# Earlier step tables for group 0 and another place for the bias rows in a hybrid decoder step

## The chip, the cores and the metric

The kernel runs on the 8 cores of one Trainium2 chip, one launch, without traffic between the cores. The metric is the device time in microseconds of the slowest core; lower is better. The engines are called here as in the profile: PE (TensorE) with its weight loads PEld, DVE (VectorE), ACT (ScalarE), POOL (GpSimd) and SP, which issues most transfers.

## What is computed

One inference step of a decoder with two layers, for a prompt of 512 tokens and for 8 samples of one token. Layer 0 mixes tokens with a state space scan, layer 1 with a gated MLP over chunks of 128 positions; each is followed by a squared-ReLU MLP. Cut to what the change touches:

```python
# layer 0, mamba2_mixer (h is the normed input)
proj = h @ w_in                                    # z, x, B, C and the step sizes dt_raw
xbc_act = silu(conv_b + causal conv of 4 taps over x, B, C)
dt = softplus(dt_raw + dt_bias); a = dt * -exp(a_log)
y, h_final = ssd_scan(x, dt, A, B, C, h0)          # uses decays exp(cumsum(a)) inside chunks of 128
y = (y + x * d_skip) * silu(z); y = y * rsqrt(mean(y*y per group) + eps) * norm_g
out = y @ w_out
# layer 1, chunk_mlp_mixer
gz = gelu(h @ w_in + b_in)                         # 4096 columns: u (2048) and v (2048)
v = rmsnorm(gz[..., 2048:], v_g)                   # v_g: the 2048 norm weights
s = (causal 128x128 matrix per group) @ v + b_s
out = (u * s) @ w_out
```

Everything is float32 in and out. The kernel forms a float32 product as three products of rounded parts: high by high, high by low and low by high.

## The kernel before

Each core handles 128 tokens of its own and the tokens ahead of them that its scan needs, 512 in all; four cores take the prompt, four the samples. The weights come as 120 blocks of 128 x 2048 numbers, 1 MB each, in the order of their use. A block lands in one of eleven raw buffers; ACT rounds it into a high half (line 1021), DVE subtracts that from the raw block into a low half (line 1296; three of them, and half of block 0, are POOL's, lines 501 and 529), and PE then uses both. SP sends for a block when its buffer is free. On ACT and on DVE the function `prepare` makes halves of blocks up to a given number, and `prepare_next` makes the next one. Every engine runs its own list in a fixed order written out by hand; semaphores order the engines among each other.

**The scan layer.** Eight groups (g = 0 to 7) follow each other. For each, PE forms five projection units (B, C, two of x, z; `project`, its products at line 591 in the helper `three`), and between them the scan of the group before it: `scan_1` (decays, transposes, C by B), `scan_2` (line 725, the states), `scan_3` and `scan_4`. For each unit ACT makes the first tap of the convolution (`tap0`, line 1080), DVE the three others (`taps`, lines 1367 to 1382). In group 0 alone the step sizes are made: `time_steps` and `decay_sums` on PE, `softplus` and `decay_exps` (lines 1061 to 1064) on ACT, `step_biased` and `step_sums` on DVE, and last three small tables on DVE (lines 1513, 1515 and 1517) that `scan_inputs` (lines 1398 to 1404) reads in the next group. ACT's first tap of group 1 (its `tap0(1, 0)`) waits for all three, since its output lies over their inputs. Line 1404 makes the last operand of `scan_2`. In DVE's loop group 0 makes the low halves of blocks 3, 4 and 5 ahead of the three tables; block 4 feeds x of group 1, block 5 its z.

On POOL, `mask_a` (line 507) multiplies the mask by the step decays, once for each part; group 1's waits for the transposes of `scan_1` of group 0.

**The gated MLP layer.** Blocks 64 to 87. `gelu_columns` forms 512 columns of u or v from two blocks (v0 to v3, then u0 to u3: blocks 64 to 77 and 80, 81); at the end of such a bank `bias_columns` (line 930) adds the bias by one more product. Its weights are rows of `root_parts`: the root of each token's mean square, in a high and a low part; its moving operand holds the bias in a high and a low part. High by high, high by low and low by high are three rows, at partitions 64, 65 and 96 of the tiles yT_hi and yT_lo (`B_ROWS` within the slice `BIASES`, 33 partitions). ACT then takes the gelu of the bank (line 1240). `vg_rows` (line 940) copies the norm weights of v to all partitions, by four products of two rows of ones with two rows of weights. In the order of PE these visits are: v0 and v1 together, v2, v3, the norm weights, u0, u1, u2, u3. The product of line 964 makes the roots ahead of the first of them; ACT copies it (line 1232). `mix` (line 952) applies the position matrices, `rows_to_features` (line 888) transposes.

The rows are put in place by `bias_rows` on POOL after the scan layer: two memsets (line 561), then eight small transfers (lines 568 and 570).

Of the kernel before, what the change touches and what calls it, by code (L numbers as in the profile page):

```python
# [14 lines left out]
F32 = mybir.dt.float32  # L15
F32R = mybir.dt.float32r
# [4 lines left out]
P = 128  # L21
# [8 lines left out]
GROUPS = 8  # L30
# [8 lines left out]
EPS = 1e-5  # L39
CORES = 8  # L40
LANES = (32, 64)
B_ROWS = (0, 1, 32)
BIASES = slice(64, 97)
PROMPT_CORES = (0, 2, 4, 6)
SAMPLE_CORES = (1, 3, 5, 7)

# [113 lines left out]
def program(nc):  # L160
# [25 lines left out]
    with ctx:  # L186
        def sb(name, shape, dt=F32):
            return ctx.enter_context(nc.sbuf_tensor(name, shape, dt))

        def sem(name):  # L190
            return ctx.enter_context(nc.semaphore(name))
# [6 lines left out]
        yT_hi = sb("yT_hi", [P, 2 * GROUPS, CH], F32R)  # L198
        yT_lo = sb("yT_lo", [P, 2 * GROUPS, CH], F32R)
# [2 lines left out]
        mask = sb("mask_sb", [P, P])  # L202
        ident = sb("ident", [P, P])
        ones = sb("ones", [P, P])
        eps = sb("eps", [P, 1])
        ss = sb("ss", [P, 16])
        root = sb("root", [P, 16])
# [2 lines left out]
        root_parts = sb("root_parts", [P, P], F32R)  # L210
# [97 lines left out]
        gated = a_tokm  # L308

        b_cols, b_hi, b_lo = (conv_rows.rearrange("p a b -> p (a b)")[:, 48 * i:48 * i + 48] for i in range(3))  # L310
        b_parts = [part.rearrange("p k t -> p (k t)")[BIASES, :] for part in (yT_hi, yT_lo)]
        vg_parts = yT_hi.rearrange("p k t -> p (k t)")[0:2, :]
        y_tile = u_act.rearrange("p a b -> p (a b)").unsqueeze(1)

        hT_hi = h_hi[:, 0:2, :].rearrange("p a t -> p (a t)").rearrange("p (k t) -> p k t", t=CH)
# [2 lines left out]
        ps = ctx.enter_context(nc.psum_tensor("ps", [P, 8, 512], F32))  # L318
# [8 lines left out]
        def gelu_bank(kind, i):  # L327
            return UP + (i if kind == "v" else i % 2)

        def aT(src, c):  # L330
# [10 lines left out]
        made, eps_made, selected, cleared = sem("made"), sem("eps_made"), sem("selected"), sem("cleared")  # L341
# [30 lines left out]
        b_cleared, b_hi_done, b_lo_done, b_placed = sem("b_cleared"), sem("b_hi_done"), sem("b_lo_done"), sem("b_placed")  # L372
        wmix_done, gelu_done, vss_done, vsum_done, vroot_done, vr_done, v_done = (
            sem("wmix_done"), sem("gelu_done"), sem("vss_done"), sem("vsum_done"), sem("vroot_done"),
            sem("vr_done"), sem("v_done"))
        biased, vg_mm = sem("biased"), sem("vg_mm")
        diag_done, row_mm, rows_done = sem("diag_done"), sem("row_mm"), sem("rows_done")
        mix_mm, v_stored, y_done, y_stored = (
            sem("mix_mm"), sem("v_stored"), [sem("y_done0"), sem("y_done1")], sem("y_stored"))
# [118 lines left out]
        def _(pool):  # L498
# [13 lines left out]
            nc.gpsimd.memset(ident[:, :], 1.0).then_inc(made, 1)  # L512
            nc.gpsimd.memset(later[:, :], 1.0).then_inc(made, 1)
            nc.gpsimd.memset(ones[:, :], 1.0).then_inc(made, 1)
            pool.wait_ge(made, 3)
            nc.gpsimd.affine_select(out=ident[:, :], in_=ident[:, :], compare_op=ALU.is_equal, fill=0.0, base=0,
                                    pattern=[[-1, P]], channel_multiplier=1).then_inc(selected, 1)
# [1 line left out]
                                    pattern=[[-1, P]], channel_multiplier=1).then_inc(selected, 1)  # L519
            nc.gpsimd.memset(w_dt2[:, :, 2 * HEADS:P].bitcast(F32), 0.0).then_inc(cleared, 1)  # L520
            pool.dma_start(bmix[:, :], bmix_in).then_inc(mix_landed, 16)

            pool.wait_ge(dtw_landed, 16)
            nc.gpsimd.tensor_copy(w_dt2[:, :, 0:HEADS], w_dt[:, :, :]).then_inc(wdt_hi_done, 1)
# [32 lines left out]
            def bias_rows():  # L557

                pool.wait_ge(o_done, W_OUT)
                for i in range(2):  # L560
                    nc.gpsimd.memset(b_parts[i].bitcast(F32), 0.0).then_inc(b_cleared, 1)
                pool.wait_ge(b_cleared, 2)
                pool.wait_ge(b_hi_done, 1)
                pool.wait_ge(b_lo_done, 1)
                for i in range(2):
                    parts = slice(P // 2 * (1 - i), P // 2 * (2 - i))
                    for row, src in zip(B_ROWS, (b_hi, b_lo, b_hi)):
                        pool.dma_start(b_parts[i].bitcast(F32)[row:row + 1, :], src[parts, 0:32]).then_inc(b_placed, 16)
                for i, src in enumerate((b_hi, b_lo)):
                    pool.dma_start(vg_parts.bitcast(F32)[i:i + 1, :], src[:, 32:48]).then_inc(b_placed, 16)  # L570

            pool.wait_ge(pool_lo_done, 1)
            bias_rows()
# [13 lines left out]
        def _(pe):  # L587
# [14 lines left out]
            for c in range(NC):  # L602
                pe.wait_ge(xn_done, c + 1)
                for k in range(KT):
# [5 lines left out]
                    mm = pe.transpose(ps[:, k, c * CH:(c + 1) * CH], x_early[:, c, k * P:(k + 1) * P], ident[:, :])  # L610
# [313 lines left out]
            def bias_columns(kind, i):  # L924

                half = 0 if kind == "v" else 1
                pe.wait_ge(b_placed, 16 * (2 * len(B_ROWS) + 2))
                pe.wait_ge(rows_done, 2)

                pe.matmul(ps[:, gelu_bank(kind, i), :], root_parts[BIASES, :], b_parts[half][:, 512 * i:512 * i + 512],  # L930
                          start=False, stop=True).then_inc(biased, 1)

            def vg_bank(i):
                return (ACC, ACC + 1, UP + 2, UP + 3)[i]

            def vg_rows():

                pe.wait_ge(gelu_done, 4)
                for i in range(4):
                    mm = pe.matmul(ps[:, vg_bank(i), :], ones[0:2, :].bitcast(F32R), vg_parts[:, 512 * i:512 * i + 512],  # L940
                                   start=True, stop=True)
                mm.then_inc(vg_mm, 1)

# [342 lines left out]
        def _(dve):  # L1286
# [183 lines left out]
            def prepare_next():  # L1470
                prepare(split[0])
# [11 lines left out]
            for g in range(GROUPS):  # L1483
                taps(g, 0)
                if g:
                    scan_inputs(g - 1)
                    scan_decays(g - 1)
                if g > 1:
                    norm_y(g - 2)
                c_sum(g)  # L1490
                taps(g, 1)
                if g > 1:
                    y_low(g - 2)
                if g == 0:
                    step_biased()
                    step_sums()
                taps(g, 2)
                if g:
                    add_earlier(g - 1)
                prepare_next()  # L1500
                if g in O_AT:
                    add_out(g)
                    prepare_next()
                taps(g, 3)
                if g:
                    gate_y(g - 1)
                    states(g - 1)
                prepare_next()
                if g < GROUPS - 1:
                    prepare_next()  # L1510
                if g == 0:
                    dve.wait_ge(dt_exp, 3)
                    nc.vector.tensor_tensor(dt_e[:, 0:NC - 1, :], dt_t[:, 0:NC - 1, :], e_suf[:, 0:NC - 1, :], ALU.mult)\
                      .then_inc(dt_end, 1)
                    nc.vector.tensor_copy(dt_e[:, NC - 1, :], dt_t[:, NC - 1, :]).then_inc(dt_end, 1)

                    nc.vector.tensor_scalar(e_sel[:, 0, :], e_suf[:, NC - 1, :], sel[:, 0, 0:1], sel[:, 0, 1:2],
                                            ALU.mult, ALU.add).then_inc(dt_end, 1)


            prepare(o_block(3, 1))
# [71 lines left out]
            prepare(B_CM + 4)  # L1593

            dve.wait_ge(rows_done, 1)
            row = slice(BIASES.stop - 1, BIASES.stop)
            nc.vector.tensor_tensor(root_parts[row, :], ps[row, MIX + 1, 2 * P:3 * P], root_parts[row, :].bitcast(F32), ALU.subtract)\
              .then_inc(rows_done, 1)
            dve.wait_ge(wmix_landed, 16)
# [166 lines left out]
```

## Time and profile before

| | us |
|---|---|
| median of 3 runs (lowest, highest) | 545.54 (544.84, 546.19) |
| the profiled execution | 545.65 |
| its span, slowest core (core 1) | 543.9 |
| spans of the 8 cores | 541.8 to 543.9 |
| busy: PE, PEld, DVE, ACT, POOL | 521.1, 430.7, 448.1, 396.4, 58.5 |

The span goes from the first to the last instruction of a core; the time of an execution is a little longer. Times in the rows below are microseconds from the start of the span of core 1. PE's products overlap, and their ends are modelled: the distance between the starts of two products tells more than their durations. Where a row ends in square brackets, the engine stood idle so long before it, and the name behind the arrow ended that; "issue" stands for time in which the profile shows nothing that was waited for.

### The profile page before, as it was taken

What the parts mean: (1) busy time and instruction counts of PE and PEld (TensorE: products, weight loads), DVE (VectorE), ACT (ScalarE), POOL (GpSimd) and SP (SyncE); (2) the same over time, 40 slices, a digit from 0 to 9 for tenths busy, and PEclk for the clock granted to TensorE, in tenths of its full rate; (3) what the DMA queues carried; (4) which work ended last, traced back from release to release, by engine and by line L of the source; (5) the groups of instructions that cost most, each with busy time, mean ns of one, the idle gap of its engine ahead of it and who ended that gap; (6) DMA issues with size and microseconds to landing.
All of it is one profiled execution on the core that took longest, in us unless ns stands there. A gap on an engine that the chain in (4) does not pass through costs nothing.

```text
span 543.9 us, 7215 instructions; the slowest of 8 cores (541.8 to 543.9 us)
## 1 busy us (share of the span) xinstructions
PE 521.1 (96%) x2700; PEld 430.7 (79%) x2700; DVE 448.1 (82%) x556; ACT 396.4 (73%) x454; POOL 58.5 (11%) x66
## 2 busy tenths in 40 slices
PE   3899899999999999999889999999999999999995
PEld 2688788888888888888667888887778787888884
DVE  2767899898989998889678888878898869988874
ACT  5658468585857586768579888779986679878882
POOL 1201201010101020201343000021000030000000
PEclk9999999999999999999999999999999999999998
DMA  7996334343455373718898999999999999999941
GB/s 202 325 340 213 139 117 155 116 156 117 154 178 172 122 225 146 245 40 295 233 314 260 340 342 345 338 345 326 337 342 342 354 341 344 327 343 342 346 167 39
DMA packets 21507, 134.97 MB, mean 248 GB/s; under 512 B 3072, under 2 KB 3904, under 8 KB 6240
## 3 DMA queue, kind: packets, MB, share of 16 engines
q1 hardware_dynamic: 19584, 129.53, 70.7%
q0 software_dynamic: 1888, 4.98, 2.8%
q8 instruction: 22, 0.36, 0.3%
q14 instruction: 13, 0.11, 0.1%
HBM read 131.65 MB, written 2.79 MB: 247 GB/s over the span
## 4 chain that ended last, share of the span: by engine, by line
PE 78%; DVE 7%; ACT 6%; DMA 4%; issue 2%; SPq 2%; POOL 0%; ACTq 0%; DVEq 0%
PE ps L591 65%; DMA w_raw<-w_blocks 3%; DVE w_lo L1296 3%; ACT w_hi L1021 2%; PE ps L725 2%; PE ps L716 2%; PE ps L688 1%; PE ps L888 1%; DVE arena L1376 1%; DMA conv_rows<-vg 1%; ACT h L1021 1%; PE ps L744 1%; SPq L475 1%; PE ps L747 1%; PE ps L952 1%
## 5 line engine op out<-in xcount | busy, mean ns | idle before, releaser
L1296 DVE TENSOR_TENSOR w_lo<-w_raw,w_hi 128x2048 fp32r<-128x2048 f32 (+1 forms) x81 | 183.0, 2280 | 32.7 <-ACT w_hi L1021 32.3
L591 PE MATMUL ps<-w_hi,h 128*128 128x512 f32 (+1 forms) x656 | 198.5, 376 | 1.7 <-DVE h L1571 0.9
L1021 ACT ACTIVATE w_hi<-w_raw 128x2048 fp32r<-128x2048 f32 (+1 forms) x82 | 154.2, 1895 | 8.9 <-PE ps L591 4.7
L591 PEld LDWEIGHTS ps<-w_hi,h 128*128 128x128 f32 x656 | 119.6, 188 | 25.7 <-issue 2.2
L591 PE MATMUL ps<-w_lo,h 128*128 128x512 f32 (+1 forms) x328 | 121.2, 370 | 0.0
L591 PE MATMUL ps<-h,w_hi 128*128 128x512 f32 x368 | 115.0, 394 | 0.0
L591 PEld LDWEIGHTS ps<-h,w_hi 128*128 128x128 f32 x368 | 68.0, 188 | 13.5
L591 PE MATMUL ps<-h,w_lo 128*128 128x512 f32 x184 | 71.7, 390 | 0.0
L591 PEld LDWEIGHTS ps<-w_lo,h 128*128 128x128 f32 x328 | 61.9, 189 | 9.4
L591 PE MATMUL ps<-h 128*128 128x512 f32 x264 | 65.0, 393 | 1.5 <-DVE h L1296 1.4
L591 PEld LDWEIGHTS ps<-h 128*128 128x128 f32 x264 | 49.1, 188 | 13.3 <-DVE h L1296 2.2
L1376 DVE SCALAR_TENSOR_TENSOR arena<-ps,feat_sb,arena 128x511 f32<-128x511 f32 (+2 forms) x72 | 53.7, 746 | 1.7
L1296 DVE TENSOR_TENSOR h<-w_raw,h 128x2048 fp32r<-128x2048 f32 x21 | 48.1, 2289 | 5.7 <-ACT h L1021 5.7
L591 PEld LDWEIGHTS ps<-h,w_lo 128*128 128x128 f32 x184 | 34.5, 188 | 7.4
L1021 ACT ACTIVATE h<-w_raw 128x2048 fp32r<-128x2048 f32 x21 | 40.0, 1907 | 0.4 <-PE ps L591 0.4
L1080 ACT ACTIVATE arena<-ps,feat_sb 128x512 f32<-128x512 f32 x24 | 18.6, 775 | 25.5 <-PE ps L591 21.0
L1021 ACT ACTIVATE w_hi<-arena 128x2048 fp32r<-128x2048 f32 x14 | 26.7, 1911 | 3.8 <-PE ps L591 3.8
L1296 DVE TENSOR_TENSOR w_lo<-arena,w_hi 128x2048 fp32r<-128x2048 f32 x12 | 27.3, 2288 | 1.6 <-ACT w_hi L1021 1.5
L1199 ACT ACTIVATE h<-ps 128x512 fp32r<-128x512 f32 x20 | 12.0, 598 | 18.3 <-PE ps L888 18.3
L1154 ACT ACTIVATE arena<-ps 128x256 f32<-128x256 f32 x8 | 3.1, 384 | 25.0 <-PE ps L591 25.0
L1571 DVE TENSOR_TENSOR h<-ps,h 128x512 fp32r<-128x512 f32 x20 | 13.7, 687 | 6.4 <-ACT h L1199 6.4
L540 POOL DMA_DIRECT2D arena<-hstate x8 | 4.6, 575 | 133.6 <-DVE arena L1432 133.6
(217 smaller groups left out, 670.6 us busy)
## 6 DMA issues: line engine op xcount, KB each, us to landing
w_raw<-w_blocks SPq DMA_DIRECT2D x102, 1024.0 KB, 11.8
arena<-w_blocks SPq DMA_DIRECT2D x17, 1024.0 KB, 10.6
arena<-hstate POOLq DMA_DIRECT2D x8, 256.0 KB, 3.1
st_out<-arena POOLq DMA_DIRECT2D x8, 256.0 KB, 3.0
arena<-x_in SPq DMA_DIRECT2D x3, 512.0 KB, 6.5
w_raw<-w_blocks SPq DMA_DIRECT2D x2, 512.0 KB, 11.7
x<-x_in SPq DMA_DIRECT2D x1, 512.0 KB, 8.9
arena<-wmix POOLq DMA_DIRECT2D x1, 512.0 KB, 10.4
```

What stands on the lines that cost most here:

```text
L475: sp.dma_start(dst, src).then_inc(const_landed, 16)
L591: mm = pe.matmul(out, left[a], right[b], start=first and n == 0, stop=last and n == 2)
L688: pe.matmul(ps[:, bank, 0:2 * (TS - t0)].rearrange("p (a t) -> p a t", a=2), w[0][:, k, P:2 * P], h[:, :, k, t0:TS], start=k == 0, stop=False)
L716: mm = pe.transpose(ps[:, bank, c * CH:(c + 1) * CH], a[:, n, c * CH:(c + 1) * CH], ident[:, :])
L725: pe.matmul(ps[:, B_BTR, GD:2 * GD], b_tok[:, c, :], xdt[:, c, :], start=c == 0, stop=c == NC - 2)
L744: pe.matmul(ps[rows_, B_Y, c0:c0 + CH], xdt[:, NC - 1, cols], decay[:, hl, :], start=True, stop=False)
L1021: nc.scalar.activation(high(b)[:, cols], raw(b)[:, cols], ACT.Copy).then_inc(hi_done, 1)
L1080: nc.scalar.activation(act_tile(g, i), src, ACT.Identity, bias=feat[:, c0 + 4:c0 + 5], scale=feat[:, c0 + 3:c0 + 4]).then_inc(tap0_done, 1)
L1199: nc.scalar.activation(aT(h_hi, j), ps[:, TR + j % 2, :].rearrange("p (k t) -> p k t", t=CH), ACT.Copy)\
L1296: nc.vector.tensor_tensor(low(b)[:, cols], raw(b)[:, cols], high(b)[:, cols].bitcast(F32), ALU.subtract).then_inc(lo_done, 1)
L1376: nc.vector.scalar_tensor_tensor(out=dst, in0=src, scalar=feat[:, c0 + tap:c0 + tap + 1], in1=dst, op0=ALU.mult, op1=ALU.add).then_inc(tap ...
L1571: nc.vector.tensor_tensor(aT(h_lo, j), ps[:, TR + j % 2, :].rearrange("p (k t) -> p k t", t=CH), aT(h_hi, j).bitcast(F32), ALU.subtract).t ...
```

## The change

Three edits. On DVE, in group 0, the low half of block 5 is made after the three step tables and not ahead of them. The three bias rows lie at partitions 0, 32 and 64, and line 930 takes partitions 0 to 64 of both operands, 65 rows. The two rows of norm weights lie at partitions 96 and 97, and line 940 takes all 128 partitions: its weights are a new tile, `vg_pick`, with ones in these two rows and zeros elsewhere. For that POOL fills `vg_pick` at the start with a memset ahead of the one wait for the first three and a second memset of two rows behind the transfer of `bmix`, with waits; `bias_rows` clears all 128 partitions of both tiles in place of 33; and PE waits for `vg_pick` ahead of line 940. DVE makes the low part of the root at partition 64 in place of 96 (line 1597).

```diff
--- before.py
+++ after.py
@@ -39,8 +39,8 @@
 EPS = 1e-5
 CORES = 8
 LANES = (32, 64)
-B_ROWS = (0, 1, 32)
-BIASES = slice(64, 97)
+B_ROWS = (0, 32, 64)
+VG_ROW = 96
 PROMPT_CORES = (0, 2, 4, 6)
 SAMPLE_CORES = (1, 3, 5, 7)
 
@@ -202,6 +202,7 @@
         mask = sb("mask_sb", [P, P])
         ident = sb("ident", [P, P])
         ones = sb("ones", [P, P])
+        vg_pick = sb("vg_pick", [P, P])
         eps = sb("eps", [P, 1])
         ss = sb("ss", [P, 16])
         root = sb("root", [P, 16])
@@ -308,8 +309,8 @@
         gated = a_tokm
 
         b_cols, b_hi, b_lo = (conv_rows.rearrange("p a b -> p (a b)")[:, 48 * i:48 * i + 48] for i in range(3))
-        b_parts = [part.rearrange("p k t -> p (k t)")[BIASES, :] for part in (yT_hi, yT_lo)]
-        vg_parts = yT_hi.rearrange("p k t -> p (k t)")[0:2, :]
+        b_parts = [part.rearrange("p k t -> p (k t)") for part in (yT_hi, yT_lo)]
+        vg_parts = yT_hi.rearrange("p k t -> p (k t)")
         y_tile = u_act.rearrange("p a b -> p (a b)").unsqueeze(1)
 
         hT_hi = h_hi[:, 0:2, :].rearrange("p a t -> p (a t)").rearrange("p (k t) -> p k t", t=CH)
@@ -373,7 +374,7 @@
         wmix_done, gelu_done, vss_done, vsum_done, vroot_done, vr_done, v_done = (
             sem("wmix_done"), sem("gelu_done"), sem("vss_done"), sem("vsum_done"), sem("vroot_done"),
             sem("vr_done"), sem("v_done"))
-        biased, vg_mm = sem("biased"), sem("vg_mm")
+        biased, vg_mm, pick_made = sem("biased"), sem("vg_mm"), sem("pick_made")
         diag_done, row_mm, rows_done = sem("diag_done"), sem("row_mm"), sem("rows_done")
         mix_mm, v_stored, y_done, y_stored = (
             sem("mix_mm"), sem("v_stored"), [sem("y_done0"), sem("y_done1")], sem("y_stored"))
@@ -512,6 +513,7 @@
             nc.gpsimd.memset(ident[:, :], 1.0).then_inc(made, 1)
             nc.gpsimd.memset(later[:, :], 1.0).then_inc(made, 1)
             nc.gpsimd.memset(ones[:, :], 1.0).then_inc(made, 1)
+            nc.gpsimd.memset(vg_pick[:, :], 0.0).then_inc(pick_made, 1)
             pool.wait_ge(made, 3)
             nc.gpsimd.affine_select(out=ident[:, :], in_=ident[:, :], compare_op=ALU.is_equal, fill=0.0, base=0,
                                     pattern=[[-1, P]], channel_multiplier=1).then_inc(selected, 1)
@@ -519,6 +521,10 @@
                                     pattern=[[-1, P]], channel_multiplier=1).then_inc(selected, 1)
             nc.gpsimd.memset(w_dt2[:, :, 2 * HEADS:P].bitcast(F32), 0.0).then_inc(cleared, 1)
             pool.dma_start(bmix[:, :], bmix_in).then_inc(mix_landed, 16)
+            pool.wait_ge(pick_made, 1)
+            pool.wait_ge(cleared, 1)
+            nc.gpsimd.memset(vg_pick[VG_ROW:VG_ROW + 2, :], 1.0).then_inc(pick_made, 1)
+            pool.wait_ge(pick_made, 2)
 
             pool.wait_ge(dtw_landed, 16)
             nc.gpsimd.tensor_copy(w_dt2[:, :, 0:HEADS], w_dt[:, :, :]).then_inc(wdt_hi_done, 1)
@@ -567,7 +573,7 @@
                     for row, src in zip(B_ROWS, (b_hi, b_lo, b_hi)):
                         pool.dma_start(b_parts[i].bitcast(F32)[row:row + 1, :], src[parts, 0:32]).then_inc(b_placed, 16)
                 for i, src in enumerate((b_hi, b_lo)):
-                    pool.dma_start(vg_parts.bitcast(F32)[i:i + 1, :], src[:, 32:48]).then_inc(b_placed, 16)
+                    pool.dma_start(vg_parts.bitcast(F32)[VG_ROW + i:VG_ROW + i + 1, :], src[:, 32:48]).then_inc(b_placed, 16)
 
             pool.wait_ge(pool_lo_done, 1)
             bias_rows()
@@ -927,7 +933,7 @@
                 pe.wait_ge(b_placed, 16 * (2 * len(B_ROWS) + 2))
                 pe.wait_ge(rows_done, 2)
 
-                pe.matmul(ps[:, gelu_bank(kind, i), :], root_parts[BIASES, :], b_parts[half][:, 512 * i:512 * i + 512],
+                pe.matmul(ps[:, gelu_bank(kind, i), :], root_parts[0:B_ROWS[2] + 1, :], b_parts[half][0:B_ROWS[2] + 1, 512 * i:512 * i + 512],
                           start=False, stop=True).then_inc(biased, 1)
 
             def vg_bank(i):
@@ -935,9 +941,10 @@
 
             def vg_rows():
 
+                pe.wait_ge(pick_made, 2)
                 pe.wait_ge(gelu_done, 4)
                 for i in range(4):
-                    mm = pe.matmul(ps[:, vg_bank(i), :], ones[0:2, :].bitcast(F32R), vg_parts[:, 512 * i:512 * i + 512],
+                    mm = pe.matmul(ps[:, vg_bank(i), :], vg_pick[:, :].bitcast(F32R), vg_parts[:, 512 * i:512 * i + 512],
                                    start=True, stop=True)
                 mm.then_inc(vg_mm, 1)
 
@@ -1506,7 +1513,7 @@
                     gate_y(g - 1)
                     states(g - 1)
                 prepare_next()
-                if g < GROUPS - 1:
+                if g and g < GROUPS - 1:
                     prepare_next()
                 if g == 0:
                     dve.wait_ge(dt_exp, 3)
@@ -1516,6 +1523,7 @@
 
                     nc.vector.tensor_scalar(e_sel[:, 0, :], e_suf[:, NC - 1, :], sel[:, 0, 0:1], sel[:, 0, 1:2],
                                             ALU.mult, ALU.add).then_inc(dt_end, 1)
+                    prepare_next()
 
 
             prepare(o_block(3, 1))
@@ -1593,7 +1601,7 @@
             prepare(B_CM + 4)
 
             dve.wait_ge(rows_done, 1)
-            row = slice(BIASES.stop - 1, BIASES.stop)
+            row = slice(B_ROWS[2], B_ROWS[2] + 1)
             nc.vector.tensor_tensor(root_parts[row, :], ps[row, MIX + 1, 2 * P:3 * P], root_parts[row, :].bitcast(F32), ALU.subtract)\
               .then_inc(rows_done, 1)
             dve.wait_ge(wmix_landed, 16)
```

## Rows read from the trace of the kernel before

**Rows 1.** The page's chain of work that ended last, by engine.
```profile
PE 78%; DVE 7%; ACT 6%; DMA 4%; issue 2%; SPq 2%; POOL 0%; ACTq 0%; DVEq 0%
```

**Rows 2.** Timeline of PE: start, duration, engine, line, operation, operands, count; groups 1 and 2.
```profile
56.45 0.68 PE L591 MATMUL ps<-h,w_hi 128*128 128x512 f32 x2
...
63.64 1.53 PE L725 MATMUL ps<-arena 128*128 128x256 f32 x6 [1.51 <-DVE arena L1404]
...
85.36 0.68 PE L591 MATMUL ps<-h,w_hi 128*128 128x512 f32 x2
...
90.88 1.46 PE L725 MATMUL ps<-arena 128*128 128x256 f32 x6
```

**Rows 3.** Timeline of the weight loads (PEld) in the gated MLP layer.
```profile
378.82 0.29 PEld L930 LDWEIGHTS ps<-yT_hi,root_parts 33*128 33x128 f32 x2 [0.35 <-issue]
...
388.35 0.19 PEld L591 LDWEIGHTS ps<-w_hi,h 128*128 128x128 f32 x1 [0.16 <-DVE w_lo L1296]
...
394.72 0.76 PEld L940 LDWEIGHTS ps<-yT_hi,ones 2*128 2x128 f32 x4 [0.36 <-issue]
...
409.75 0.59 PEld L888 LDWEIGHTS ps<-ident,arena 128*128 128x128 f32 x4
```

**Rows 4.** Timeline of DVE around the step tables and the scan of group 0.
```profile
53.80 2.29 DVE L1296 TENSOR_TENSOR w_lo<-w_raw,w_hi 128x2048 fp32r<-128x2048 f32 x1 [2.10 <-ACT w_hi L1021]
56.01 1.10 DVE L1513 TENSOR_TENSOR arena<-arena 128x96 f32<-128x96 f32 x1
57.03 1.01 DVE L1515 COPY arena<-arena 128x32 f32<-128x32 f32 x1
57.96 0.29 DVE L1517 TENSOR_SCALAR arena<-arena 128x32 f32<-128x32 f32 x1
59.10 0.17 DVE L1367 TENSOR_TENSOR conv_rows<-ps,arena 128x6 f32<-128x6 f32 x1 [0.85 <-ACT arena L1080]
...
63.07 0.42 DVE L1404 TENSOR_TENSOR arena<-arena 128x256 f32<-128x256 f32 x1
```

**Rows 5.** Timeline of ACT: the last of the exponentials, and the first tap of group 1.
```profile
51.74 0.23 ACT L1064 ACTIVATE arena<-ps 128x64 f32<-128x64 f32 x1
...
58.29 0.78 ACT L1080 ACTIVATE arena<-ps,feat_sb 128x512 f32<-128x512 f32 x1 [4.51 <-DVE arena L1517]
```

**Rows 6.** Timeline of POOL over the whole run.
```profile
15.82 0.39 POOL L524 CAST yT_hi<-arena 128x256 fp32r<-128x256 f32 x1 [12.71 <-DMA arena<-w_dt]
...
54.87 2.13 POOL L507 TENSOR_TENSOR yT_hi<-mask_sb,arena 128x512 fp32r<-128x512 f32 x1 [11.32 <-PE ps L717]
56.96 1.05 POOL L507 TENSOR_TENSOR yT_lo<-mask_sb,arena 128x512 fp32r<-128x512 f32 x1
...
278.51 1.81 POOL L561 MEMSET yT_hi<- 33x2048 f32 x1
```

**Rows 7.** Timeline of PE around bias v3 (at 391.32) and block 75.
```profile
391.00 0.39 PE L591 MATMUL ps<-w_hi,h 128*128 128x512 f32 x1
...
392.08 0.40 PE L591 MATMUL ps<-w_lo,h 128*128 128x512 f32 x1
...
402.79 0.58 PE L591 MATMUL ps<-w_hi,h 128*128 128x512 f32 x1
```

**Rows 8.** Busy time by stretch: PE, PEld, DVE, ACT, POOL, granted clock, DMA share, GB/s.
```profile
376.20:395.30 19.10, 19.10 (x79) 13.97 (x78) 16.55 (x9) 18.93 (x21) 0.00 (x0) 1.00 0.99 332
```

**Rows 9.** Timeline of ACT: the copy of the roots, ahead of the first bias product.
```profile
376.20 0.28 ACT L1232 ACTIVATE root_parts<-ps 128x128 fp32r<-128x128 f32 x1 [0.95 <-PE ps L964]
```

**Rows 10.** Timeline of DVE: low halves of blocks 71, 72 and of 75 to 77.
```profile
386.01 4.49 DVE L1296 TENSOR_TENSOR w_lo<-w_raw,w_hi 128x2048 fp32r<-128x2048 f32 x2 [2.04 <-ACT w_hi L1021]
...
398.70 6.87 DVE L1296 TENSOR_TENSOR w_lo<-w_raw,w_hi 128x2048 fp32r<-128x2048 f32 x3
```

**Rows 11.** Waits of ACT after 250 us, first and last of 16: total, times, longest.
```profile
ACT h L1199 <- PE ps L888: 18.3, 16, 1.8
...
ACT root L1250 <- DVE ss L1604: 0.2, 1, 0.2
```

## Prediction

> **What bounds the kernel now.** I read the chain of work that ended last first: TensorE (PE) carries 78% of it [rows 1], and from the first projection to the final sum PE seldom stops. So the question for each edit is whether it removes time in which PE stands still or runs below its pace. Next I read PE's own pace and its gaps in order of time. At pace, one projection unit of 24 products takes 90.88 - 85.36 = 5.52 us, 0.23 us a product; the same unit one group earlier takes 63.64 - 56.45 = 7.19 us, and the row that ends it shows PE waiting 1.51 us for VectorE (DVE) line 1404 [rows 2]. That is 1.67 us lost once, about 64 us into the run; the step tables of the change lie on the chain that leads to it. Then I read the products at lines 930 and 940, which the second half of the change touches, by their weight loads: a load normally starts while the product before it runs, but the loads of lines 930 and 940 start only when the array is free, after 0.35 and 0.36 us of "issue", with nothing that they wait for. The four transposes of line 888, which also stand behind waits, show no such gap [rows 3]. What sets the two apart is the shape: 33 and 2 rows against 128.
>
> **Part 1, the step tables.** Before, DVE's queue holds: low half of block 4, low half of block 5, three table steps, taps of group 1. The low half of block 5 cannot start before ScalarE (ACT) has made that block's high half: it runs 53.80 to 56.09, after 2.10 us of waiting. The tables follow at 56.01 and last to 58.25, 1.10 + 1.01 + 0.29 us of instructions [rows 4]. Their inputs are the exponentials of lines 1061 to 1064, ready at 51.74 + 0.23 = 51.97, and ACT's first tap of group 1 waits for the last table, 4.51 us, until 58.29 [rows 5].
> After the change the tables run from about 52.0 inside DVE's present wait. Their price there is bounded below by their widths (the one that nothing holds up takes 0.29) and above by 1.10 + 1.01 + 0.29 = 2.4, the sum seen before. I take 0.8, since the two long ones coincide with GpSimd's mask products at 54.87 to 57.00 and 56.96 to 58.01, of which nothing runs at 52 [rows 4, 6]. At 0.8 they end at 52.8, 1.0 us before the low half can start, so that half keeps its 53.80 to 56.09; at 2.4 it would move by 0.6. ACT's tap then starts when the high half of block 5 is done, about 53.8, and is done ahead of 56.09. DVE's taps of group 1, which started at 59.10, start at 56.1: 3.0 us earlier, and everything behind them on DVE up to line 1404, which ended at 63.07 + 0.42 = 63.49, comes at 60.5 [rows 4]. PE's 24 products end at pace 5.5 us after 56.45, at 61.97: PE no longer waits there, with 1.5 us in hand, and gains 1.67 us, not 3.0. At 2.4 us of tables the 1.5 in hand still covers the 0.6.
> What is late next: PE itself. In the groups that follow, PE sets the period, so ACT, DVE and the transfers, which follow its releases, move with it. I carry the 1.67.
>
> **Part 2, the bias rows and the norm weights.** A visit of PE to line 930 or 940 is priced between two products at pace. For bias v3 the product before starts at 391.00 and the second one behind at 392.08: 1.08 us for three slots of 0.23, so 0.39 too much [rows 7]. There are eight visits: bias v0 with v1, v2, v3, the norm weights, u0, u1, u2, u3; the other seven show the same two pauses, into the visit and out of it, and I price them alike. At 128 rows a product has neither. The norm weights become 128 rows: their visit saves 0.39. The bias products become 65 rows, which no row of this trace shows. Bounds: nothing saved (as at 33 rows), or 0.39 saved (as at 128). I take the second, because a block of 65 rows no longer fits a half of the array, and both short forms that pay here would.
> [...]
> Not all of it reaches the end. Between 376.20 and 395.3 ACT is busy 18.93 of 19.10 us [rows 8], and this run of work starts with a copy that waits for the product of line 964, ahead of every bias product [rows 9]. So the high half of block 71 ends at 386.0 whatever the bias products do; DVE waits 2.04 us for it and finishes the low half at 386.01 + 2.29 = 388.30 [rows 10]; and PE's first weight load of that block, at 388.35, is already released by that low half [rows 3]. PE has no room to come earlier there. The two visits ahead of it (v0 with v1; v2) therefore give 0.8 us that PE spends waiting at 388.3. The six behind it: 6 x 0.39 = 2.34 us. The tightest place behind it is block 75: its low half is the first of three from 398.70, done at 398.70 + 2.29 = 401.0 and tied to the same full ACT [rows 10]; PE comes to it at 402.79 [rows 7], and three visits earlier at 401.6, still 0.6 us later than the half. From u1 on ACT and DVE wait for PE and move with it.
> GpSimd costs: one more memset and one of two rows at the start, in a wait of 12.71 us for the step weights; the bias memsets, the first at 278.51 with 1.81 us, grow from 33 to 128 partitions at the same 2048 columns [rows 6], and even four times as long, 14.5 us for both, they would end 80 us before the bias products. The eight small transfers stay eight. The new wait on PE ahead of line 940 is for the memsets at the start, long done. I put all this at nothing.
> Transfers: ACT's waits after 250 us form 16 lines and none names a weight block [rows 11], so blocks land before they are wanted, and a PE some 4 us earlier still follows its buffers.
>
> **The sum.** The profiled execution has a span of 543.9 us and 545.65 us in all, 0.11 above the median of the runs. 545.65 - 1.67 - 2.34 = 541.64; against the median 541.5. I say 541.5.
>
> **Rivals.**
> A, the 65-row products still pay: then only the norm weights' visit and the tables count, 545.54 - 1.67 - 0.39 = 543.5. For it: no such shape in the trace; 33 rows and 2 rows pay alike [rows 3]. This is also the case in which the change doesn't do what its second half says. [...]
> B, the wait at block 71 gives way, so that all eight visits count: 545.54 - 1.67 - 8 x 0.39 = 540.7. It would need ACT to reach that block earlier; the rows show ACT full.
> C, the tables gain nothing on PE, because DVE or ACT falls behind elsewhere in group 1, as with a slow first tap: 545.54 - 2.34 = 543.2. Against it: 1.5 us in hand at line 1404.
> [...]
>
> **How the numbers follow.** Forecast 0.74, A 0.12, B 0.06, C 0.04, D 0.04. The predicted time is the forecast's. Its own range is 540.7 to 542.5. The unknown price of 65 rows is bounded by A, so the range takes A and C in: 540.4 to 543.7, which leaves out D and the tails. About 0.3% is what a measurement here can tell from no change: 543.9 is the line. Forecast, B and C lie below it and A mostly: faster 0.90, same 0.06, slower 0.04.
>
> **What would show it.** The tables of group 0 lie between 51.9 and 53.8 us at 0.2 to 0.3 us each; ACT's first tap of group 1 starts near 53.8; PE's gap ahead of line 725 in that group is gone, and the unit takes 5.5 us. Loads of lines 930 and 940 carry no "issue" gap, and the products stand 0.23 us apart. A new PE wait of about 0.8 us for a low half stands at block 71, some 13 us after the start of the v columns. The prediction is wrong if PE's gap at group 1 only moves, if bias visits still take 0.39 extra, or if ACT starts to wait for weight blocks near the end.

## The result and the profile after

The changed kernel took 542.05 us (median of 4 runs, 541.30 to 542.68), the kernel before 545.58 beside it: a ratio of 0.9936, interval 0.9920 to 0.9952, so 3.5 us less, where the forecast was 541.5 and 4.0 less. Both halves of the change do on PE what the prediction said, within 0.13 us; behind them weight blocks come late at the end, which the prediction had ruled out. The profiled execution took 542.02 us with a span of 540.3, on core 0; the other cores' spans are 538.0 to 539.1. Times of whole kernels here and below are medians over the executions in the faster of two states; single ones of 583 to 617 us are left out.

The page of the changed kernel: its chain by engine, the group of ACT's high halves (busy, mean ns | idle ahead of them and what ended most of it), and the issues of weight blocks (KB each, median us to landing).
```profile
PE 78%; ACT 7%; DMA 6%; DVE 5%; issue 2%; SPq 0%; ACTq 0%; DVEq 0%
...
L1028 ACT ACTIVATE w_hi<-w_raw 128x2048 fp32r<-128x2048 f32 (+1 forms) x82 | 154.3, 1896 | 9.8 <-DMA w_raw<-w_blocks 5.6
...
w_raw<-w_blocks SPq DMA_DIRECT2D x102, 1024.0 KB, 14.4
```
The share of PE is what it was [rows 1], DVE's fell by 2 points, and that of the transfers rose from 4 to 6%. Of the 5.6 us for which this group of ACT's high halves waits for weight blocks, two waits, 2.5 us together, lie after 250 us; with the high halves that are written to h or read from arena ACT waits 6.0 us for blocks there, and before it waited for none [rows 11].

Timeline of DVE, changed kernel, core 0: the tables and the scan of group 0, and the low halves of blocks 71 and 72.
```profile
51.19 0.26 DVE L1520 TENSOR_TENSOR arena<-arena 128x96 f32<-128x96 f32 x1
51.37 0.17 DVE L1522 COPY arena<-arena 128x32 f32<-128x32 f32 x1
51.45 0.30 DVE L1524 TENSOR_SCALAR arena<-arena 128x32 f32<-128x32 f32 x1
52.99 2.29 DVE L1303 TENSOR_TENSOR w_lo<-w_raw,w_hi 128x2048 fp32r<-128x2048 f32 x1 [1.24 <-ACT w_hi L1028]
55.20 0.16 DVE L1374 TENSOR_TENSOR conv_rows<-ps,arena 128x6 f32<-128x6 f32 x1
...
59.17 0.42 DVE L1411 TENSOR_TENSOR arena<-arena 128x256 f32<-128x256 f32 x1
...
382.86 4.49 DVE L1303 TENSOR_TENSOR w_lo<-w_raw,w_hi 128x2048 fp32r<-128x2048 f32 x2 [2.06 <-ACT w_hi L1028]
```
Against [rows 4] the three tables take 0.56 us from first to last instead of 2.24, inside DVE's wait for the high half; the taps follow the low half at once.

Timeline of PE, changed kernel, core 0: the unit of group 1 and the product behind it; then block 71, bias v3 (L936, line 930 before) and the norm weights (L947, line 940 before).
```profile
55.77 0.68 PE L597 MATMUL ps<-h,w_hi 128*128 128x512 f32 x2
...
61.29 1.46 PE L731 MATMUL ps<-arena 128*128 128x256 f32 x6
...
385.21 0.50 PE L597 MATMUL ps<-w_hi,h 128*128 128x512 f32 x1 [0.50 <-DVE w_lo L1303]
...
387.83 0.40 PE L597 MATMUL ps<-w_hi,h 128*128 128x512 f32 x1
388.07 0.40 PE L936 MATMUL ps<-yT_hi,root_parts 65*128 65x512 f32 x1
388.30 0.40 PE L597 MATMUL ps<-w_hi,h 128*128 128x512 f32 x1
388.53 0.40 PE L597 MATMUL ps<-w_lo,h 128*128 128x512 f32 x1
...
391.05 1.10 PE L947 MATMUL ps<-yT_hi,vg_pick 128*128 128x512 f32 x4
391.99 0.39 PE L597 MATMUL ps<-w_hi,h 128*128 128x512 f32 x1
```
The unit takes 61.29 - 55.77 = 5.52 us, PE's own pace, and the wait of [rows 2] is gone. From the product before bias v3 to the second one behind it pass 388.53 - 387.83 = 0.70 us, three slots of 0.23, where [rows 7] have 1.08. A wait for a low half stands at block 71, new.

Timeline of the weight loads (PEld), same core: the same three places. None has the "issue" of [rows 3].
```profile
385.21 0.19 PEld L597 LDWEIGHTS ps<-w_hi,h 128*128 128x128 f32 x1 [0.92 <-DVE w_lo L1303]
...
387.84 0.19 PEld L936 LDWEIGHTS ps<-yT_hi,root_parts 65*128 65x128 f32 x1
...
390.82 0.89 PEld L947 LDWEIGHTS ps<-yT_hi,vg_pick 128*128 128x128 f32 x4
```

Timeline of ACT, same core, near the end: high halves of late blocks.
```profile
504.87 1.92 ACT L1028 ACTIVATE w_hi<-arena 128x2048 fp32r<-128x2048 f32 x1 [1.59 <-DMA arena<-w_blocks]
...
514.04 1.92 ACT L1028 ACTIVATE w_hi<-w_raw 128x2048 fp32r<-128x2048 f32 x1 [1.15 <-DMA w_raw<-w_blocks]
517.33 1.92 ACT L1028 ACTIVATE w_hi<-w_raw 128x2048 fp32r<-128x2048 f32 x1 [1.37 <-DMA w_raw<-w_blocks]
...
521.35 1.92 ACT L1028 ACTIVATE h<-w_raw 128x2048 fp32r<-128x2048 f32 x1 [1.62 <-DMA w_raw<-w_blocks]
```
Before, no wait of ACT after 250 us named a weight block [rows 11]. The next two fences show why. Issues of weight blocks between 470 and 530 us on core 0 (KB each, median us to landing), kernel before:
```profile
w_raw<-w_blocks SPq DMA_DIRECT2D x13, 1024.0 KB, 14.0
```
and changed kernel:
```profile
w_raw<-w_blocks SPq DMA_DIRECT2D x12, 1024.0 KB, 18.1
```
On this core the blocks are asked for earlier and are in flight 4 us longer. The DMA engines have no room: busy time by stretch (PE, PEld, DVE, ACT, POOL, granted clock, DMA share, GB/s), changed kernel, core 0:
```profile
400.00:440.00 40.00, 40.00 (x187) 33.10 (x186) 34.20 (x29) 29.35 (x27) 3.86 (x1) 1.00 0.99 344
...
480.00:500.00 20.00, 20.00 (x94) 16.52 (x93) 17.77 (x10) 15.76 (x14) 0.00 (x0) 1.00 1.00 348
500.00:524.00 24.00, 23.08 (x105) 18.43 (x104) 18.12 (x11) 17.80 (x14) 0.00 (x0) 1.00 0.94 317
```
and kernel before, core 1:
```profile
480.00:500.00 20.00, 20.00 (x92) 16.53 (x91) 16.52 (x9) 16.81 (x13) 0.00 (x0) 1.00 1.00 343
500.00:524.00 24.00, 24.00 (x113) 19.88 (x112) 20.44 (x12) 18.72 (x15) 0.00 (x0) 1.00 0.97 334
```
The DMA engines were as full before; what is new is that in the last of these stretches PE is 0.92 us short. Set against each other in the traces (landing of a block, start of its conversion on ACT), the smallest lead of a block behind 250 us was 1.9 to 3.1 us on the eight cores before, and is 0.0 to 2.5 after, under 0.3 on five of them (cores 0, 1, 2, 4 and 7).

PE's gain by stretch, from the starts of its products, changed kernel less kernel before, median of the eight cores:

| stretch | us |
|---|---|
| group 1's first unit to the scan of group 0 (tables) | -1.54 |
| visits v0 with v1, and v2, with the wait at block 71 | 0.00 |
| visits v3, norm weights, u0, u1, u2 | -1.97 |
| visit u3 and the rest of PE's work | -0.36; core 0 +1.45, core 1 +0.35 |

So the median core gains 1.54 + 1.97 + 0.36 = 3.87 us with u3. Behind that visit two cores give some of it back, core 0 1.45 + 0.36 = 1.81 us.

### The profile page after: what moved, and what is told of

It is laid out like the page before. It is cut to its first block, busy times and chain, and to the rows that moved or that the text cites. A ratio compares the mean times of both kernels' runs of the same rounds, so it can differ in the third digit from the quotient of the medians.

```text
span 540.3 us, 7220 instructions; the slowest of 8 cores (538.0 to 540.3 us)
## 1 busy us (share of the span) xinstructions
PE 518.4 (96%) x2700; PEld 431.5 (80%) x2700; DVE 446.4 (83%) x556; ACT 396.5 (73%) x454; POOL 59.7 (11%) x68
## 4 chain that ended last, share of the span: by engine, by line
PE 78%; ACT 7%; DMA 6%; DVE 5%; issue 2%; SPq 0%; ACTq 0%; DVEq 0%
PE ps L597 63%; DMA w_raw<-w_blocks 6%; DVE w_lo L1303 4%; ACT w_hi L1028 2%; PE ps L694 2%; PE ps L722 2%; PE ps L731 2%; ACT h L1028 1%; PE ps L894 1%; PE ps L750 1%; PE ps L753 1%; PE ps L696 1%; PE ps L712 1%; PE ps L625 1%; PE ps L959 1%
```

## The experiments

They ran in three groups (e1 to e4; a2, e5 to e7; e8 to e11), the first two on one chip, the third on another, each beside the kernel before on the same chip, where that took 547.73, 548.38 and 547.37 us. "PE" below is the table above for that kernel, against the profile of the kernel before from the first chip: with whole blocks it was profiled on no other, so a loss at the end holds also what the kernel before itself loses on that chip.

**e1, the tables alone.** In group 0 the second block is prepared behind the tables; lines 42 to 43 and 930 to 940 stay.
```
-                if g < GROUPS - 1:
+                if g and g < GROUPS - 1:
...
+                    prepare_next()
```


> The kernel before with the step tables moved alone; the bias rows and norm weights stay at 33 and 2 rows. If the gap ahead of scan_2 of group 0 is what the tables are worth, the three tables run between 51.9 and 53.8 us, the gap of 1.4 to 1.5 us is gone, PE reaches that place 1.55 us earlier, the eight visits cost what they did, and the time is 1.5 us below the kernel before, near 544.0. If the weight transfers already set the end, PE is 1.55 us earlier in the middle and less than 0.5 us earlier at the end, with waits of ScalarE for weight blocks in the last 30 us.

545.83 us (12 runs), ratio 0.9965 (0.9944 to 0.9986). PE: -1.54 at the scan, 0.00 in all visits. At the end the median core loses nothing, cores 0, 2 and 5 lose 1.5, 1.3 and 5.0 to late blocks in the profiled execution. The gain is 1.9 us by the medians and 0.8 to 3.1 by the interval, which holds PE's 1.54.

**e2, the rows alone.** The changed kernel with the tables back in their old place.
```
-                if g and g < GROUPS - 1:
+                if g < GROUPS - 1:
...
-                    prepare_next()
```


> The changed kernel with the step tables back behind the low half of block 5: the rows alone. If the price of a visit is its shape, the six visits from bias v3 on give 0.36 to 0.42 us each, the two ahead of block 71 give nothing because its low half ends at a fixed time (PE waits 0.5 us or more there), and PE ends 2.3 us earlier: near 543.3. If the wait at block 71 came from the tables being early, it is absent here and 0.75 us more are gained, near 542.5. No waits of ScalarE for weight blocks if it takes both parts to use up the lead of the transfers.

548.71 us (12 runs), ratio 1.0019 (0.9995 to 1.0044): no gain at all. Yet PE has its six visits, -1.97 up to u2 and u3 besides, and block 71 gives back the two ahead of it also without the tables. Behind u3 the median core is 2.63 us later, the worst 6.17. The expectation had no late blocks if it takes both parts to use up the lead; the rows alone have them. ACT's waits after 250 us (engine, line, releaser: us in total, times, longest), core 1:
```profile
ACT w_hi L1028 <- DMA w_raw<-w_blocks: 9.1, 8, 1.9
...
ACT h L1028 <- DMA w_raw<-w_blocks: 3.2, 3, 1.2
```
The products are as fast as forecast, and the time is lost behind them, where ACT waits for blocks; that the transfers are the cause is shown by e9 below.

**e3, only the neighbour moved.** The order of before; GpSimd's mask products of group 1 wait until the tables are done.
```
+                    if g == 1:
+                        pool.wait_ge(dt_end, 3)
```


> The kernel before in its own order, but GpSimd's mask products of group 1 wait until the three step tables are made. It tells the order from the port: if the two long tables (1.10 and 1.01 us) are long only because GpSimd's products run beside them, they take 0.3 us or less here, the three end near 56.7 in place of 58.25, the taps of group 1 start 1.5 us earlier and PE's gap ahead of scan_2 nearly closes (under 0.2 us left), so the time is 1.3 to 1.5 us below before, near 544.1, without any change of order. If the tables are slow by themselves, they keep 2.2 us, the gap stays 1.4 to 1.5 us and the time is that of before, 545.6.

546.72 us (10 runs), ratio 0.9977 (0.9951 to 1.0003), by itself not clear of no change. PE: -1.54 at the scan, as in e1. Timeline of DVE, core 3:
```profile
54.69 2.29 DVE L1298 TENSOR_TENSOR w_lo<-w_raw,w_hi 128x2048 fp32r<-128x2048 f32 x1 [1.82 <-ACT w_hi L1023]
56.90 0.25 DVE L1515 TENSOR_TENSOR arena<-arena 128x96 f32<-128x96 f32 x1
57.06 0.17 DVE L1517 COPY arena<-arena 128x32 f32<-128x32 f32 x1
57.15 0.30 DVE L1519 TENSOR_SCALAR arena<-arena 128x32 f32<-128x32 f32 x1
```
and of POOL, same core:
```profile
57.59 1.04 POOL L507 TENSOR_TENSOR yT_hi<-mask_sb,arena 128x512 fp32r<-128x512 f32 x1 [14.47 <-DVE arena L1519]
```
In their old place, behind the low half, the tables take 0.55 us instead of 2.24 as soon as no mask product runs beside them. What cost time was the neighbour on GpSimd, not the place in DVE's queue. The trace of before agrees: the first two tables end at 57.11 and 58.04, with the mask products at 57.00 and 58.01 [rows 4, 6]. What the two engines share, which the expectation calls the port, no run shows.

**e4, 64 rows instead of 65.** The changed kernel with the bias rows at 0, 1 and 32.
```
-B_ROWS = (0, 32, 64)
+B_ROWS = (0, 1, 32)
...
-                pe.matmul(ps[:, gelu_bank(kind, i), :], root_parts[0:B_ROWS[2] + 1, :], b_parts[half][0:B_ROWS[2] + 1, 512 * i:512 * i + 512],
+                pe.matmul(ps[:, gelu_bank(kind, i), :], root_parts[0:64, :], b_parts[half][0:64, 512 * i:512 * i + 512],
```


> The changed kernel, but the bias rows lie at partitions 0, 1 and 32 and the bias product takes partitions 0 to 63, 64 rows in place of 65. If the pause comes with a row tile of half the array, each bias visit costs 0.36 to 0.42 us more again, the norm weights' visit stays free, PE loses 1.9 us against the changed kernel and the time is near 543.7. [...]

547.11 us (9 runs), ratio 0.9976 (0.9953 to 1.0000); behind u3 the median core is 0.7 us later. PE: -1.54 at the scan; from v3 to u2 -0.44, of which the norm weights' visit is 0.41 and the four bias visits together 0.03. Timeline of the weight loads, core 3:
```profile
385.41 0.18 PEld L936 LDWEIGHTS ps<-yT_hi,root_parts 64*128 64x128 f32 x1 [0.35 <-issue]
...
391.58 0.18 PEld L936 LDWEIGHTS ps<-yT_hi,root_parts 64*128 64x128 f32 x1 [0.35 <-issue]
...
394.63 0.89 PEld L947 LDWEIGHTS ps<-yT_hi,vg_pick 128*128 128x128 f32 x4
```
The pause of 33 and 2 rows is there at 64, with its 0.35 us, and is gone at 65. So here 2, 33 and 64 rows of 128 pay alike (0.36, 0.35 and 0.35 us), 65 and 128 not at all, and the pause does not grow with the rows. What in PE makes it, no run shows.

**a2, the changed kernel again**, on this chip.

> The changed kernel itself, beside the kernel before on this chip. PE reaches the last bias visit 3.5 to 3.9 us earlier on every core whatever the chip. If the weight transfers then set the end, cores whose last blocks are converted the moment they land lose 0.4 us or more of it behind block 100, and the time is less than 3.9 us below before, between 0 and 3.5. If transfers are never late, the whole 3.9 us reach the end.

545.90 us (11 runs) against 548.38, ratio 0.9961 (0.9944 to 0.9978). PE up to u3 as on the first chip (-1.54, 0.02, -1.97); behind it the median core is 1.57 later, the worst 4.60. The gain is smaller here, and it is the end that makes it so.

**e6 and e7, the changed kernel and the kernel before with half-size late transfers.** From block 92 on only the first half of a block's columns is fetched. The engines do the work that they did, on buffers whose other half holds an older block, so the last MLP's result is not the model's.
```
+                cols = slice(0, HB // 2 if b >= 92 else HB)
-                sp.dma_start(raw(b), w_in_blocks[b]).then_inc(w_landed[slot], 16)
+                sp.dma_start(raw(b)[:, cols], w_in_blocks[b, :, cols]).then_inc(w_landed[slot], 16)
```


> The changed kernel, but of each weight block from 92 on only the first half is transferred (the other half of the buffer keeps an older block), so the last MLP moves half the bytes; every engine does the work that it did. If late transfers take back part of the gain, ScalarE waits for no weight block, PE has no wait behind 460 us, and the cores lie within about 2 us of each other at 538 to 540 us of span: 541.5 or less, below the changed kernel on the same chip by what its transfers cost, 0.5 us or more. If transfers cost nothing, it has the changed kernel's time.

> The kernel before with the same cut: of each weight block from 92 on only the first half is transferred. Against it the run of the changed kernel with that cut shows what the change is worth without late transfers: 3.7 to 4.0 us if the gain on PE and the transfers are all there is. If the time falls by as much as the changed kernel's does under the cut, the kernel before was held by its transfers equally, and the change gains the same with them.

e6: 541.50 us (4 runs), ratio 0.9881 (0.9856 to 0.9906). e7: 545.88 us (7 runs), ratio 0.9960 (0.9936 to 0.9984). In e6 no wait of ACT names a weight block and the last stretch is -0.32 to -0.39 on every core. Busy time by stretch (PE, PEld, DVE, ACT, POOL, granted clock, DMA share, GB/s), a2, core 5:
```profile
480.00:500.00 20.00, 19.38 (x90) 15.69 (x89) 15.48 (x8) 14.04 (x12) 0.00 (x0) 1.00 1.00 332
500.00:524.00 24.00, 22.53 (x102) 17.99 (x101) 18.41 (x10) 17.73 (x13) 0.00 (x0) 1.00 1.00 338
```
e6, core 3:
```profile
480.00:500.00 20.00, 20.00 (x94) 16.52 (x93) 17.60 (x10) 15.80 (x13) 0.00 (x0) 1.00 0.63 186
500.00:524.00 24.00, 24.00 (x111) 19.86 (x110) 20.44 (x11) 19.73 (x17) 0.00 (x0) 1.00 0.26 86
```
With the cut PE has no idle time in either stretch; with whole blocks the DMA engines are full and PE is 0.6 and 1.5 us short. Spans of single cores and their mean clock, a2:
```profile
core 2: 537.8 us, clock 0.995
...
core 5: 544.9 us, clock 0.998
```
and e6:
```profile
core 2: 538.2 us, clock 0.997
core 3: 539.8 us, clock 0.999
```
The cores that are held by transfers spread over 7 us; freed, all eight lie within 1.6. Between kernels without late blocks the change is worth 545.88 - 541.50 = 4.4 us (PE's own gain up to the end is 3.87 in the trace; the difference lies within the intervals), against 2.5 with them. The kernel before, too, was held by transfers on this chip: 548.38 - 545.88 = 2.5 us.

**e5, the wait at block 71 taken away.** ACT makes that block's high half ahead of the second gelu.
```
-                prepare(b + AHEAD + 2 * (kind == "v" and i == 0))
+                prepare(b + AHEAD + 2 * (kind == "v" and i == 0) + (kind == "v" and i == 1))
```


> The changed kernel, but ScalarE makes the high half of block 71 one place earlier, ahead of the gelu of v1 and not behind it. If ScalarE's full list is what holds block 71, its low half ends 1.3 us earlier, PE's wait of 0.5 us there is gone, and PE passes the place 0.75 us earlier: 4.6 us ahead of the kernel before at the last bias visit. If the low half is held by VectorE or by the transfer, the wait stays. At the end the 0.75 us show only on cores whose transfers are not late.

546.94 us (11 runs), ratio 0.9981 (0.9952 to 1.0010). Timeline of PE, core 7:
```profile
382.78 2.44 PE L597 MATMUL ps<-h 128*128 128x512 f32 x10
385.06 0.39 PE L597 MATMUL ps<-w_hi,h 128*128 128x512 f32 x1
```
The wait is gone. The stretch of v0 to v2 gives -0.81 instead of 0.02, so the two visits do pay once ACT's order lets them; 0.24 comes back by u1 (-1.73 instead of -1.97). But behind u3 the median core is 3.30 later. As a kernel it is no faster than a2.

**e8 to e11, the parts without late transfers:** e5, the rows alone, the tables alone and the kernel before, all with the cut of e6. Their edits are those above.

> The changed kernel with the high half of block 71 one place earlier on ScalarE, with only the first half of each weight block from 92 on transferred. Without late transfers the 0.6 us that PE won at block 71 reach the end: 4.5 us below the kernel before with the same cut, 0.6 below the changed kernel with it, near 540.9. If the place only moved the wait to the next block, it has 541.5.

> The rows alone, as in the run of that part, with only the first half of each weight block from 92 on transferred. With full blocks the rows alone gained nothing, and PE lost 2.6 us more than it had won behind the last bias visit. If late transfers took it, the cut gives it back: PE's last segment as before, and 2.3 us below the kernel before with the same cut, near 543.6. If something else in the last MLP holds the rows' version, it stays within 1 us of that kernel, at 545 or above.

> The step tables alone, with only the first half of each weight block from 92 on transferred: 1.55 us below the kernel before with the same cut, near 544.4, and with the rows' run the sum of the changed kernel's 3.9. If the two parts help or hinder each other, the sum is off by more than 0.7 us.

> The kernel before, with only the first half of each weight block from 92 on transferred, once more, for the comparison with the three others of this call: 545.9, with all cores within 2 us of each other.

| kernel, with the cut | us (runs) | ratio to before | less than e11 | PE's gain in its trace |
|---|---|---|---|---|
| e11, before | 545.48 (9) | 0.9964 (0.9944 to 0.9984) | | 0 |
| e10, tables alone | 544.29 (5) | 0.9930 (0.9907 to 0.9954) | 1.2 | 1.54 |
| e9, rows alone | 543.81 (6) | 0.9923 (0.9901 to 0.9945) | 1.7 | 1.97 + 0.36 = 2.33 |
| e8, e5 with the cut | 541.45 (6) | 0.9882 (0.9857 to 0.9907) | 4.0 | 1.54 + 0.82 + 1.71 + 0.36 = 4.43 |

The rows, worth nothing in e2, are worth 1.7 us here, and PE's last stretch goes from +2.63 to -0.36: the transfers had taken them. Each gain is somewhat below PE's own, by less than its interval of some 1.2 us either way. The two parts sum to 1.2 + 1.7 = 2.9 us, off the expected 3.9 by more than the 0.7 that was to tell whether they help or hinder each other; with these intervals the times can't decide that. In PE's starts the parts add up: 1.54 + 2.33 = 3.87. e8 is inconclusive: PE is 4.43 - 3.87 = 0.56 us ahead of e6's, and the times, 541.45 and 541.50 in different groups, can't tell them apart.

## Why the prediction was right, and where it was wrong

**Tables: right, mis-sized by a tenth.** They ran inside DVE's wait, in 0.56 us where 0.8 was taken. On core 0 line 1404 (now 1411) started at 62.65 before and starts at 59.17, 3.5 us earlier; 0.4 of that is the unit of PE starting earlier on this core, so 3.1 against a forecast of 3.0. PE gained 1.54 on the median core against 1.67. The 1.67 was read on core 1, and on core 1 it is what the traces show (-1.66); six other cores had a smaller gap to lose. e3 bears out the reason given for the tables' old length.

**Bias rows and norm weights: right.** The 0.39 taken for each visit measured 0.36 to 0.42, the six came to 2.33 against 2.34, and 65 rows are free of the pause (three slots in 0.70 us, no issue ahead of the load). Rivals A and D, in which 65 rows paid as much as 33 or more, fall with it, as C does with the tables' gain. That 65 rows would go as 128 do, being more than half of them, was the author's estimate from three shapes, 2 and 33 rows that paid and 128 that didn't [rows 3, 7]; no row of before showed a shape between. The runs bear it out: 64 rows cost a pause (0.35 us of issue ahead of the load, e4), 65 none. That such a load starts only when the array is free is the author's reading and was not shown: on core 1 of before the load of v0 with v1 starts 0.32 us behind the start of the product ahead of it (378.82 after 378.50) and 0.07 ahead of that product's modelled end, 378.89.

**Block 71: right.** The two visits ahead of it give 0.00, in the change and in the rows alone; what PE loses there is 0.38 + 0.38 = 0.76 by its starts, against a forecast of 0.8, though the row itself names only 0.50 of waiting on PE and 0.92 on the load. Rival B fell, and e5 shows that ACT's order alone holds it.

**GpSimd's extra memsets: right.** They hide. Timeline of POOL, changed kernel, core 0:
```profile
3.25 0.20 POOL L526 MEMSET vg_pick<- 2x128 f32 x1
16.40 1.38 POOL L530 CAST yT_hi<-arena 128x256 fp32r<-128x256 f32 x1 [12.95 <-DMA arena<-w_dt]
...
275.75 1.83 POOL L567 MEMSET yT_hi<- 128x2048 f32 x1
```
The wait for the step weights still stands behind the new ones (12.71 us in [rows 6]; the cast behind it takes 1.38 us here and 0.40 on the other cores, 0.39 before), and the bias memset takes the same at 128 partitions, 1.83 us, as at 33, 1.81 [rows 6].

**Transfers: wrong.** The step that failed is "blocks land before they are wanted, and a PE some 4 us earlier still follows its buffers", by which the sum has no term for transfers. It rested on ACT's having no wait for a block [rows 11]. That says that the lead was above zero, and not how far: it was 1.9 to 3.1 us at its smallest, less than the 4 that PE was to gain. From about 290 us to the end of the stream the DMA engines are full, before as after (on core 0 a share of 0.98 to 1.00 and 329 to 348 GB/s from 290 to 500 us, and 0.94 from 500 to 524), and a transfer that was asked for earlier did not always land earlier. Block 119 is asked for 2.7 to 6.0 us earlier on the eight cores. On cores 0, 2 and 4 it lands within 1.0 us of its old time, on cores 1 and 7 2 us earlier, and only on cores 3, 5 and 6 as much earlier (3.8 to 5.0 us) as it was asked for. At block 117 the median lead is 2.3 us before and 0.1 in the change, and on the chip of e1 and e2 0.7 with the tables alone and 0.0 with the rows alone. The last sentence of the prediction named this as what would make it wrong (ACT starts to wait for weight blocks near the end), with no price. Its price was 1.8 us on core 0 here, and 545.90 - 541.50 = 4.4 us where e6 ran, of which the kernel before already paid 2.5.

The forecast still missed by only 0.5: in the profiled executions the slowest core's span fell by 3.6 us (543.9 on core 1 to 540.3 on core 0), the median core's by 3.8. That it came so close is luck of the first chip, where late blocks cost PE time on two cores alone; in a2 the same change gained 2.5 us.

**What stays open.** That the tables' gain survives in e1 and the rows' doesn't in e2 fits the place of the two: the tables move PE ahead of 290 us, where the DMA engines still have room (from 200 to 250 us on core 0 a share of 0.47 before and 0.51 after), and so could move the transfers too, while the rows move PE inside the full stretch. The median landing of block 119 moves by 1.6 us in the change, from 523.3 to 521.6, close to the tables' 1.54, but between 5.0 us earlier and 1.0 later on single cores; in e1's own trace it is 523.3, with no trace of the kernel before from that chip to set it against. No run moved the stream by itself, so this is argued. In the changed kernel one core of each neighbouring pair gets its blocks later than the other (block 119 at 524.4 and 521.8 us on cores 0 and 1, 522.1 and 518.6 on 2 and 3, 521.7 and 519.2 on 4 and 5, 519.2 and 521.6 on 6 and 7). Why, and why it differs from run to run, was not tried.

## What to carry to other kernels

Before a gain on the bounding engine is carried to the end, compare for every transfer behind it the landing with the first use: an engine that shows no wait has an unknown lead, and a gain larger than the smallest lead (here 3.87 us against 1.9 to 3.1) can be cut off there if the DMA engines are full (here a share of 0.98 to 1.00), as on two of eight cores here and on six in a2. In this kernel a product of few rows (2, 33 or 64) among full ones cost a pause on both sides, 0.36 to 0.42 us a visit; filling it with zero rows to 65 or 128 removed that at no price seen here. Small VectorE steps whose length is several times that of their equals (here 1.10 and 1.01 us beside a mask product, 0.25 and 0.17 without) are to be looked at beside what GpSimd runs at that moment.

## What the runs showed of the hardware that was not expected

- The border lies exactly behind 64 rows: 0.35 us of issue at 64 (e4), nothing at 65 (the changed kernel); around a product of 65 rows the products stand 0.23 us apart, as they do at 128.
- The delay between VectorE and GpSimd goes both ways: the first two tables take 1.10 and 1.01 us beside the mask products [rows 4, 6] and 0.25 and 0.17 without (e3), and the first mask product of group 1 takes 2.00 us beside the low half of block 5 (changed kernel, 54.18, low half 52.99 to 55.28) and 1.04 where none runs (e3). The low half takes 2.29 us either way.
- With the DMA engines full, the late blocks of core 0, asked for about 4 us earlier (block 119 by 4.2), were in flight 4 us longer (median 14.0 to 18.1); on cores 3, 5 and 6 the flight of block 119 stayed as it was (15.0 to 15.7 us).
- The changed kernel with whole transfers spreads over 7 us between its cores in a2 (537.8 to 544.9), with halved late ones over 1.6 in e6 (538.2 to 539.8).
